# Expert blocks: tokens as the stationary operand, gate and up weights split and moving, the last 32 rows in column groups

## The chip, the cores and the metric

The kernel runs on one core of one Trainium2 chip. Its time is the device time of one execution in microseconds; lower is better. Engines are named as in the profile: PE is TensorE (PEld its weight loads), DVE is VectorE, ACT is ScalarE, POOL is GpSimd, SP is SyncE, and SPq or POOLq are the queues on which SP and POOL issue transfers.

## What is computed

One layer of a decoder for a prompt of 1024 tokens and 8 sample tokens: a combined projection, two kinds of attention, gates, an output projection, and a mixture of experts with 64 experts, of which every token takes 8. The change is in the last part. Cut to that part, the reference is

```python
def swiglu(x, wg, wu, wd):
    return (jax.nn.silu(x @ wg) * (x @ wu)) @ wd

def expert_block(args):
    tok, e = args
    return swiglu(h_pad[tok], w_e_gate[e], w_e_up[e], w_e_down[e])

ys = lax.map(expert_block, (row_tok.reshape(n_blocks, blk), block_e)).reshape(n_rows, D)
out = jnp.zeros((M + 1, D), ys.dtype).at[row_tok].add(ys * row_w[:, None])
```

A model row has 1024 numbers and an expert has 256 hidden units, so gate, up and down weights are 1 MiB each in float32.

## The kernel before

Everything ahead of `phase_experts` (projection, windows, stick-breaking attention, gates, output, routing) is untouched. Routing leaves a table of blocks: each block has 160 slots for rows of one expert, a full 128 and a tail of 32 (`BLK`, `TAIL`). This input gives 66 blocks that hold rows. `phase_experts` walks them in pairs (`U` = 2) in a hardware loop; each engine has its own instruction stream, ordered by hand, and semaphores tie them. Buffers with a leading 2 are used in turn by even and odd blocks (`r = j % 2`).

What each engine does for block j:

- SP (line 2150) loads gate, up and down weights of block j into `w[:, r, 0..2]`. Gate and up wait for `gu_ready` of block j-2, down waits for `y_ready` of block j-2. The order on the queue is gate, up, down of one block, then gate, up, down of the next. So gate and up of block j+1 stand behind down of block j, which waits for `y_ready` of block j-2.
- POOL gathers the 128 rows and the tail (lines 2164, 2165) once PE has turned the rows of block j-2, and scatters the finished rows with an add into memory (lines 2179, 2181) four blocks behind its gathers. The tail's 32 rows of 1024 are moved as 128 quarters of 256.
- PE, in `gate_up(j)`: 32 float32 products into `pG` (line 2230), the weights stationary and the 160 turned tokens of `xT` moving. Between four groups of 8 products it turns the rows of block j+1 with `turn_rows` (lines 2214 and 2217: twice 4 transposes, then 2 for the tail) into three banks of `pX`. Then `down(j-1)`: 12 products of 512 columns into `pY` (line 2247), in which hidden values and down weights have each been split into a rounded high part and the rest, both of type fp32r, and high by high, high by low and low by high are added up; and 8 float32 products for the tail (line 2252), 32 rows at a time side by side in the four column groups of the array, into `pQ`. The last of them gives `y_ready`.
- ACT: high part of the down weights (`w_high`, line 2277), the silu (line 2282), high part of the hidden values (line 2289), then the weighted copies of block j-1 out of PSUM (`put`, lines 2296 and 2297).
- DVE: copies of the turned rows to `xT` (`take_rows`, lines 2320 and 2322), low part of the down weights (`w_low`, line 2330), gate times up (line 2337), low part of the hidden values (line 2340).

The order of PE around the change is three lines:

```python
for j in range(U):
    gate_up(it, j, which != "last" or j < U - 1)
    if which != "first" or j > 0:
        down(it, j - 1)
```

## Time and profile before

| | |
|---|---|
| median of 3 runs | 2480.04 us (2470.74 to 2480.9) |
| the profiled execution | 2480.08 us, its span 2478.3 us |
| expert blocks | from about 1515 us to 2446 us of the span, 66 blocks |
| PE busy | 89% of the span |
| PE's granted clock, mean | 0.929 of 2.4 GHz |

The profile follows one execution. Its time differs from its span by 1.8 us. "Busy" counts an engine's computing instructions; a PE row that reads `L2230 PE MATMUL ... x4224` counts records, of which a float32 product leaves two (64 for the 32 products of a block), an fp32r product and a transpose one. In a timeline, a row starts with the start in us from the span's start and its length, and the brackets at its end tell how long the engine had been idle and what ended that.

### The profile page before, as it was taken

The numbers are of one execution on the slowest core, as the hardware profiler recorded it, in microseconds if no ns is written. First come the engines' busy times: TensorE is split into PE (matmuls) and PEld (weight loads), VectorE is DVE, ScalarE is ACT, GpSimd is POOL, SyncE is SP. The second block draws the span as 40 slices with busy tenths as digits, with TensorE's granted clock in tenths as the row PEclk, the third lists the DMA queues.
The fourth block names the chain that finished last, engine by engine and source line by source line (L and its number), as shares of the span: only waits on it lengthen the run. The fifth ranks groups of instructions, "written<-read, shape, count | busy, mean of one in ns | idle before, by whom it ended". The sixth has DMA issues, their size and how long they took to land. (4 is left out here: it accounts for less than half of the span.)

```text
span 2478.3 us, 36203 instructions
## 1 busy us (share of the span) xinstructions
PE 2199.1 (89%) x13254; PEld 1769.1 (71%) x13254; DVE 1034.4 (42%) x1712; ACT 700.7 (28%) x1173; POOL 805.4 (32%) x784
## 2 busy tenths in 40 slices
PE   7999499879499997999897953999999999999994
PEld 6776467667344446888785623889898989898983
DVE  4576778867344442111232621333333333333331
ACT  6222122145145442111222000233333333233321
POOL 2000033102455550111000173445454544554542
PEclk9999799958699998999998986999999999999997
DMA  6576611064435428883332144899999999999996
GB/s 211 187 238 208 221 43 35 29 193 116 144 111 157 142 68 276 292 293 106 119 128 98 39 121 175 287 325 323 321 320 324 326 319 325 321 324 320 325 311 175
DMA packets 182532, 520.12 MB, mean 210 GB/s; under 512 B 23054, under 2 KB 81864, under 8 KB 155992
## 3 DMA queue, kind: packets, MB, share of 16 engines
q1 hardware_dynamic: 137152, 369.24, 43.5%
q0 software_dynamic: 34912, 89.87, 14.5%
q10 hardware_dynamic: 10368, 59.73, 7.2%
q8 instruction: 57, 0.93, 0.2%
q14 instruction: 43, 0.35, 0.0%
HBM read 442.32 MB, written 124.65 MB: 229 GB/s over the span
## 5 line engine op out<-in xcount | busy, mean ns | idle before, releaser
L2230 PE MATMUL pG_e<-xT,w_e 128*128 128x160 f32 x4224 | 627.3, 302 | 2.1 <-issue 1.3
L2230 PEld LDWEIGHTS pG_e<-xT,w_e 128*128 128x128 f32 x4224 | 586.8, 197 | 29.2 <-issue 27.7
L2330 DVE TENSOR_TENSOR w_e_lo<-w_e,w_e_hi 128x2048 fp32r<-128x2048 f32 x66 | 151.4, 2294 | 341.2 <-ACT w_e_hi L2277 341.2
L564 PE MATMUL pP<-wring,hT_hi 128*128 128x512 f32 (+2 forms) x576 | 228.6, 397 | 44.8 <-DVE wring L500 42.4
L565 PE MATMUL pP<-wring,hT_hi 128*128 128x512 f32 (+2 forms) x576 | 223.6, 388 | 0.0
L566 PE MATMUL pP<-wring,hT_lo 128*128 128x512 f32 (+2 forms) x576 | 223.3, 388 | 0.0
L2277 ACT ACTIVATE w_e_hi<-w_e 128x2048 fp32r<-128x2048 f32 x66 | 126.1, 1911 | 326.8 <-DMA w_e<-in_w_e_down 326.8
L2179 POOL DMA_INDIRECT x_scratch<-y_e,target x66 | 106.8, 1618 | 337.6 <-ACT y_tail L2297 337.6
L2320 DVE COPY xT<-pX 128x512 f32<-128x512 f32 x132 | 90.8, 688 | 228.7 <-PE pX L2214 228.7
L357 POOL TENSOR_TENSOR sqr<-stage 128x512 f32<-128x512 f32 (+1 forms) x27 | 29.0, 1074 | 409.4 <-ACT stage L429 409.4
L564 PEld LDWEIGHTS pP<-wring,hT_hi 128*128 128x128 f32 (+1 forms) x576 | 105.6, 183 | 73.6 <-issue 43.9
L1462 PE MATMUL pG<-hg_hi,wg_hi 128*128 128x344 f32 x384 | 130.2, 339 | 16.6 <-DVE hg_lo L1523 16.6
L429 ACT ACTIVATE stage<-pP 128x512 f32<-128x512 f32 (+3 forms) x72 | 41.1, 571 | 335.6 <-PE pP L566 317.3
L2164 POOL DMA_INDIRECT rows<-h_scratch,index x66 | 111.2, 1684 | 54.4 <-POOL index L2161 51.0
L566 PEld LDWEIGHTS pP<-wring,hT_lo 128*128 128x128 f32 (+1 forms) x576 | 105.3, 183 | 29.0
L2296 ACT ACTIVATE y_e<-pY_e,target 128x1024 f32<-128x1024 f32 x66 | 73.6, 1115 | 181.5 <-DMA x_scratch<-y_tail,target 176.7
L565 PEld LDWEIGHTS pP<-wring,hT_hi 128*128 128x128 f32 (+1 forms) x576 | 105.9, 184 | 26.5
L1464 PE MATMUL pG<-hg_hi,wg_lo 128*128 128x344 f32 x384 | 123.7, 322 | 0.0
L1463 PE MATMUL pG<-hg_lo,wg_hi 128*128 128x344 f32 x384 | 123.7, 322 | 0.0
L1549 POOL TENSOR_TENSOR turned<-halves 128x344 f32<-128x344 f32 x24 | 27.8, 1158 | 263.2 <-DVE halves L1542 263.2
L2181 POOL DMA_INDIRECT x_scratch<-y_tail,target x66 | 104.6, 1585 | 20.1 <-issue 20.1
L750 DVE TENSOR_SCALAR low<-pZ,bias 128x512 f32<-128x512 f32 (+3 forms) x96 | 54.8, 613 | 125.3 <-PE pZ L906 125.2
(279 smaller groups left out, 3901.3 us busy)
## 6 DMA issues: line engine op xcount, KB each, us to landing
w_e<-in_w_e_gate SPq DMA_DIRECT2D x66, 1024.0 KB, 8.4
w_e<-in_w_e_up SPq DMA_DIRECT2D x66, 1024.0 KB, 13.0
w_e<-in_w_e_down SPq DMA_DIRECT2D x66, 1024.0 KB, 6.6
turned<-in_cache_sb_kv SPq DMA_DIRECT2D x128, 256.0 KB, 3.4
vbuf<-in_cache_sb_kv SPq DMA_DIRECT2D x128, 256.0 KB, 3.0
out<-in_cache_win_kv ACTq DMA_DIRECT2D x8, 4094.0 KB
turned<-in_w_in ACTq DMA_DIRECT2D x56, 256.0 KB, 5.8
turned<-in_w_in SPq DMA_DIRECT2D x16, 512.0 KB, 9.3
```

Source lines behind the costliest of these rows:

```text
L564: pe.matmul(pP[:m, i % 4, :w], hi, w_hi(u), start=(c == 0), stop=False)
L565: pe.matmul(pP[:m, i % 4, :w], hi, w_lo(u), start=False, stop=False)
L566: last = pe.matmul(pP[:m, i % 4, :w], lo, w_hi(u), start=False, stop=(c == KC - 1))
L1462: pe.matmul(pG[:, i % 2, k, :NC], w_hi[:, r, c, :], hT_hi[:, c, cols], start=(c == 0), stop=False)
L1463: pe.matmul(pG[:, i % 2, k, :NC], w_hi[:, r, c, :], hT_lo[:, c, cols], start=False, stop=False)
L1464: last = pe.matmul(pG[:, i % 2, k, :NC], w_lo[:, r, c, :], hT_hi[:, c, cols], start=False, stop=(c == KC - 1))
L2164: pool.indirect_dma_start(rows[:, r, :], None, sc["h2"], bass.IndirectOffsetOnAxis(ap=index[:, r, 0:1], axis=0)).then_inc(rows_in[r], 16)
L2179: pool.indirect_dma_start(sc["x2"], bass.IndirectOffsetOnAxis(ap=target[:, r, 0:1], axis=0), y[:, :], None, compute_op=ALU.add).then_inc(y ...
L2181: pool.indirect_dma_start(x2_quarters, bass.IndirectOffsetOnAxis(ap=target[:, r, 1:2], axis=0), y_tail[:, :], None, compute_op=ALU.add).th ...
L2230: last = pe.matmul(pG[:, k, f * BLK:(f + 1) * BLK], wv[:, c, f, :], xT[:, r, c, :], start=(c == 0), stop=(c == KC - 1))
L2277: act.activation(whi[:, r, :], w[:, r, 2, :], ACT.Copy).then_inc(whi_ready, 1)
L2330: dve.tensor_tensor(wlo[:, r, :], w[:, r, 2, :], whi[:, r, :].bitcast(F32), ALU.subtract).then_inc(wlo_ready, 1)
```

## The change

Per block j, in `phase_experts` alone:

- ACT makes a high part of gate and of up (`gu_high`) and of the two halves of the turned rows straight from `pX` (`rows_high`); DVE makes the low parts (`gu_low`, `rows_low`). `xT` is gone.
- `gate_up` is 24 fp32r products of 512 moving columns: for each of 8 pieces of the model dimension, tokens stationary, and the weights of gate and up together moving. It starts once all high and low parts are there. The rows of block j+1 are turned after pieces 1, 3 and 5. `pX` has two banks instead of three; the tail is turned into the bank of the first half, and waits for `rows_low` of the first half of that same block j+1.
- The tail of 32 rows: 8 float32 products of 512 moving columns in the four column groups (`pW`), each group holding the sum over two of the eight pieces. They read the unsplit weights; the last gives `gut_ready`, for which the loads of gate and up two blocks later now wait.
- The hidden values now come out with tokens in the partitions. `turn_hidden(j)`, after `down(j-1)` on PE, turns them with 2 transposes, and folds the four partial sums of the tail while turning it, by 4 products with `fold` (four identities of 32 stacked), into `pH`. High and low parts of the hidden values, and the tail's silu and product, are then made from `pH`.
- The order on ACT and DVE changes: all splits of block j+1 first, then silu and product of block j, the split of down, and the rest.

Core of the diff:

```diff
+        ghi = sb("w_gu_hi", [P, 2, 2, KC, DE], F32R)
+        glo = sb("w_gu_lo", [P, 2, 2, KC, DE], F32R)
...
+        xhi = sb("xT_hi", [P, 2, KC, P], F32R)
+        xlo = sb("xT_lo", [P, 2, KC, P], F32R)
+        xt = sb("xT_tail", [P, 2, KC, TAIL])
+        silu = sb("silu_e", [P, DE])
+        hid = sb("hid_e", [P, NF, P])
+        part = sb("part_tail", [P, 2, NF, P])
...
-        pX = ctx.enter_context(nc.psum_tensor("pX", [P, 3, 512], F32))
-        pG = ctx.enter_context(nc.psum_tensor("pG_e", [P, 2, 512], F32))
+        pX = ctx.enter_context(nc.psum_tensor("pX", [P, 2, 512], F32))
+        pG = ctx.enter_context(nc.psum_tensor("pG_e", [P, 2, DE], F32))
+        pW = ctx.enter_context(nc.psum_tensor("pW_e", [P, 2, DE], F32))
+        pH = ctx.enter_context(nc.psum_tensor("pH_e", [P, 512], F32))
...
+                                if k == 2:
+                                    sp.wait_ge(y_ready, it * U + (j - 1))
+                                else:
+                                    sp.wait_ge(gut_ready, it * U + (j - 1))
...
                     if q == 0:
                         pe.wait_ge(rows_in[r], it * (U * 16) + 32 * (j // 2 + 1))
-                    if seen(it, j, 1):
-                        pe.wait_ge(xT_ready, it * (3 * U) + (3 * (j - 1) + q + 1))
+                        if seen(it, j, 1):
+                            pe.wait_ge(xt_ready, it * U + j)
+                    elif q == 1:
+                        if seen(it, j, 1):
+                            pe.wait_ge(xlo_ready, it * (2 * U) + 2 * j)
+                    else:
...
                 def gate_up(it, j, turn_next):
                     r = j % 2
-                    pe.wait_ge(xT_ready, it * (3 * U) + (3 * j + 3))
+                    pe.wait_ge(xlo_ready, it * (2 * U) + (2 * j + 2))
+                    pe.wait_ge(glo_ready, it * (2 * U) + (2 * j + 2))
                     if seen(it, j, 1):
                         pe.wait_ge(hid_ready, it * U + j)
+                    n = 0
+                    for c in range(KC):
+                        for xs, ws in ((xhi, ghi), (xhi, glo), (xlo, ghi)):
+                            last = pe.matmul(pG[:, :, :], xs[:, r, c, :], ws[:, r, :, c, :], start=(n == 0), stop=(n == 3 * KC - 1))
+                            n += 1
+                        if c == KC - 1:
+                            last.then_inc(gu_ready, 1)
+                        elif turn_next and c in (1, 3, 5):
+                            turn_rows(it, j + 1, c // 2)
+                    pe.wait_ge(xt_ready, it * U + (j + 1))
+                    if seen(it, j, 1):
+                        pe.wait_ge(part_ready, it * U + j)
+                    for m in range(KC // QT):
+                        for q in range(QT):
+                            c = m * QT + q
+                            last = pe.matmul(pW[q * TAIL:(q + 1) * TAIL, :, :], xt[:, r, c, :],
+                                             w[:, r, 0:2, c * DE:(c + 1) * DE], start=(m == 0), stop=(m == KC // QT - 1))
+                    last.then_inc(gut_ready, 1)
+
+                def turn_hidden(it, j):
+
+                    pe.wait_ge(hid_ready, it * U + (j + 1))
+                    pe.wait_ge(part_ready, it * U + (j + 1))
+                    if seen(it, j, 1):
+                        pe.wait_ge(hlo_ready, it * U + j)
+                        pe.wait_ge(hid_t_ready, it * U + j)
+                    for f in range(NF):
+                        pe.transpose(hT[:, f, :], hid[:, f, :], ident[:, :])
                     for k in range(2):
-                        pe.wait_ge(w_in[k][r], it * (U * 8) + 16 * (j // 2 + 1))
                         for f in range(NF):
-                            wv = w[:, r, k, :].rearrange("p (c q f) -> p c f q", c=KC, f=NF)
-                            for c in range(KC):
-                                last = pe.matmul(pG[:, k, f * BLK:(f + 1) * BLK], wv[:, c, f, :], xT[:, r, c, :], start=(c == 0), stop=(c == KC - 1))
-                            if k == 1 and f == NF - 1:
-                                last.then_inc(gu_ready, 1)
-                            elif turn_next:
-                                turn_rows(it, j + 1, 2 * k + f)
+                            last = pe.matmul(gT[:, k, f, :], part[:, k, f, :], fold[:, :], start=True, stop=True)
+                    last.then_inc(hT_psum, 1)
...
+                    pe.wait_ge(hid_t_ready, it * U + (j + 1))
...
                         gate_up(it, j, which != "last" or j < U - 1)
                         if which != "first" or j > 0:
                             down(it, j - 1)
+                        turn_hidden(it, j)
...
+                def gu_high(it, j, k):
+                    r = j % 2
+                    act.wait_ge(w_in[k][r], it * (U * 8) + 16 * (j // 2 + 1))
+                    if seen(it, j, 2):
+                        act.wait_ge(gu_ready, it * U + (j - 1))
+                    act.activation(ghi[:, r, k, :, :].rearrange("p c f -> p (c f)"), w[:, r, k, :], ACT.Copy).then_inc(ghi_ready, 1)
+
+                def rows_high(it, j, q):
+                    r = j % 2
+                    act.wait_ge(x_psum, it * (3 * U) + (3 * j + q + 1))
+                    if seen(it, j, 2):
+                        act.wait_ge(gu_ready, it * U + (j - 1))
+                    act.activation(xhi[:, r, 4 * q:4 * q + 4, :], pX[:, q, :].rearrange("p (c t) -> p c t", t=P), ACT.Copy).then_inc(xhi_ready, 1)
...
                 def hid_high(it, j):
                     r = j % 2
-                    act.wait_ge(hid_ready, it * U + (j + 1))
+                    act.wait_ge(hT_psum, it * U + (j + 1))
                     if seen(it, j, 2):
                         act.wait_ge(y_ready, it * U + (j - 1))
-                    act.activation(hhi[:, r, :, :], hid[:, r, :, :P], ACT.Copy).then_inc(hhi_ready, 1)
+                    act.activation(hhi[:, r, :, :], hT, ACT.Copy).then_inc(hhi_ready, 1)
+                    if seen(it, j, 1):
+                        act.wait_ge(hid_t_ready, it * U + j)
...
                 def body(it, which):
                     for j in range(U):
+                        if which != "last" or j < U - 1:
+                            gu_high(it, j + 1, 0)
+                            rows_high(it, j + 1, 0)
+                            gu_high(it, j + 1, 1)
+                            rows_high(it, j + 1, 1)
+                        gate(it, j)
                         w_high(it, j)
-                        gate(it, j)
-                        hid_high(it, j)
                         if which != "first" or j > 0:
                             put(it, j - 1)
...
+                def gu_low(it, j, k):
                     r = j % 2
-                    dve.wait_ge(x_psum, it * (3 * U) + (3 * j + q + 1))
+                    dve.wait_ge(ghi_ready, it * (2 * U) + (2 * j + k + 1))
                     if seen(it, j, 2):
                         dve.wait_ge(gu_ready, it * U + (j - 1))
-                    if q < 2:
-                        dve.tensor_copy(xT[:, r, 4 * q:4 * q + 4, :P], pX[:, q, :].rearrange("p (c t) -> p c t", t=P)).then_inc(xT_ready, 1)
...
+                def rows_low(it, j, q):
+                    r = j % 2
+                    dve.wait_ge(xhi_ready, it * (2 * U) + (2 * j + q + 1))
+                    if seen(it, j, 2):
+                        dve.wait_ge(gu_ready, it * U + (j - 1))
+                    dve.tensor_tensor(xlo[:, r, 4 * q:4 * q + 4, :], pX[:, q, :].rearrange("p (c t) -> p c t", t=P),
+                                      xhi[:, r, 4 * q:4 * q + 4, :].bitcast(F32), ALU.subtract).then_inc(xlo_ready, 1)
...
                 def gate(it, j):
+                    dve.wait_ge(silu_ready, it * U + (j + 1))
+                    if seen(it, j, 1):
+                        dve.wait_ge(hT_psum, it * U + j)
+                    by_half = lambda ap: ap.rearrange("p (q f) -> p f q", f=NF)
+                    dve.tensor_tensor(hid[:, :, :], by_half(silu[:, :]), by_half(pG[:, 1, :]), ALU.mult).then_inc(hid_ready, 1)
+                    dve.wait_ge(gut_ready, it * U + (j + 1))
+                    dve.tensor_copy(part[:, :, :, :], pW[:, :, :].rearrange("p k (q f) -> p k f q", f=NF)).then_inc(part_ready, 1)
+
...
                 def body(it, which):
                     for j in range(U):
-                        ahead = which != "last" or j < U - 1
-                        if ahead:
-                            take_rows(it, j + 1, 0)
+                        if which != "last" or j < U - 1:
+                            gu_low(it, j + 1, 0)
+                            rows_low(it, j + 1, 0)
+                            gu_low(it, j + 1, 1)
+                            rows_low(it, j + 1, 1)
+                            take_tail(it, j + 1)
+                        gate(it, j)
                         w_low(it, j)
-                        if ahead:
-                            take_rows(it, j + 1, 1)
-                            take_rows(it, j + 1, 2)
-                        gate(it, j)
```

What the change moves, at two places. First PE, in the loop, from the last group of transposes in `gate_up(j)` to the end of `down(j-1)` and what follows. Before:

```order
L2214 MATMUL pX<-ident,rows 128x128 x4
L2230 MATMUL pG_e<-xT,w_e 128x160 x8
L2217 MATMUL pX<-ident,rows_tail 128x128 x2
L2230 MATMUL pG_e<-xT,w_e 128x160 x8
L2242 ISA
L2247 MATMUL pY_e<-w_e_hi,hid_hi 128x512 x2
```

and with the change:

```order
L2239 REGISTER_ALU
L2246 MATMUL pX<-ident,rows_tail 128x128 x2
L2258 MATMUL pG_e<-w_gu_hi,xT_hi 128x512
L2258 MATMUL pG_e<-w_gu_lo,xT_hi 128x512
L2258 MATMUL pG_e<-w_gu_hi,xT_lo 128x512
L2258 MATMUL pG_e<-w_gu_hi,xT_hi 128x512
L2258 MATMUL pG_e<-w_gu_lo,xT_hi 128x512
L2258 MATMUL pG_e<-w_gu_hi,xT_lo 128x512
L2270 MATMUL pW_e<-w_e,xT_tail 32x512 x8
L2294 REGISTER_ALU
L2299 MATMUL pY_e<-w_e_hi,hid_hi 128x512 x2
```

Behind the tail's transposes stand 6 of the 24 products, the 8 tail products, and the whole of `down`. The row of line 2246 is where PE now waits for `rows_low` of block j+1.

Second, DVE in the loop, from the first step for block j+1 to the product of gate and up of block j. Before:

```order
L2320 COPY xT<-pX 128x4x128
L2327 REGISTER_ALU
L2329 REGISTER_ALU
L2330 TENSOR_TENSOR w_e_lo<-w_e,w_e_hi 128x2048
L2316 REGISTER_ALU
L2320 COPY xT<-pX 128x4x128
L2316 REGISTER_ALU
L2322 COPY xT<-pX 128x8x32
L2337 TENSOR_TENSOR hid_e<-silu_e,pG_e 128x320
```

and with the change:

```order
L2407 TENSOR_TENSOR w_gu_lo<-w_e,w_gu_hi 128x2048
L2415 TENSOR_TENSOR xT_lo<-pX,xT_hi 128x512
L2404 REGISTER_ALU
L2407 TENSOR_TENSOR w_gu_lo<-w_e,w_gu_hi 128x2048
L2415 TENSOR_TENSOR xT_lo<-pX,xT_hi 128x512
L2420 ISA
L2423 COPY xT_tail<-pX 128x256
L2434 REGISTER_ALU
L2438 TENSOR_TENSOR hid_e<-silu_e,pG_e 128x256
L2440 COPY part_tail<-pW_e 128x512
```

The step that frees the first bank of `pX` (line 2415, first of two) now stands behind the low part of the gate weights (line 2407, first of two), where before it was a copy that needed the turned rows alone.

## Rows read from the trace of the kernel before

**Rows 1.** The page's head, and the waits of SP's queue from 1600 to 2400 us.

```profile
span 2478.3 us, 36203 instructions
...
SPq L2150 <- PE pQ_e L2252: 642.6, 57, 11.9
```

**Rows 2.** Busy time by stretch: us, PE, PEld, DVE, ACT, POOL, clock, DMA share, GB/s.

```profile
1524.00:1530.00 6.00, 2.39 (x10) 1.99 (x10) 1.71 (x3) 1.06 (x1) 0.18 (x1) 0.50 1.01 418
...
2000.00:2100.00 100.00, 100.00 (x741) 90.14 (x741) 33.90 (x43) 31.21 (x37) 47.23 (x42) 1.00 1.00 324
```

**Rows 3.** The chain that ended last, from 1600 us on: by line, and one piece.

```profile
by line: PE pG_e L2230 61.9%; PE pY_e L2247 19.4%; PE pQ_e L2252 7.0%; PE pX L2214 6.0%; PE pX L2217 1.5%; issue 0.7%; DMA x_scratch<-y_tail,target 0.6%; POOL x_scratch L2181 0.2%; ACT y_e L2296 0.1%; POOL x_scratch L2179 0.1%; ACT y_tail L
...
2009.54 2.80 PE pY_e L2247 x12
```

**Rows 4.** Timeline, one block: start, length, engine, line, what; idle before.

```profile
2013.40 0.33 SPq L2150 DMA_DIRECT2D w_e<-in_w_e_down  x1
...
2014.91 0.34 SPq L2150 DMA_DIRECT2D w_e<-in_w_e_gate  x1
...
2020.65 1.91 ACT L2277 ACTIVATE w_e_hi<-w_e 128x2048 fp32r<-128x2048 f32 x1 [5.10 <-DMA w_e<-in_w_e_down]
...
2022.59 2.29 DVE L2330 TENSOR_TENSOR w_e_lo<-w_e,w_e_hi 128x2048 fp32r<-128x2048 f32 x1 [5.71 <-ACT w_e_hi L2277]
...
2023.08 0.73 PE L2247 MATMUL pY_e<-w_e_hi,hid_hi 128*128 128x512 f32 x2
...
2026.08 0.59 PEld L2252 LDWEIGHTS pQ_e<-w_e,hid_e 128*32 128x32 f32 x16 [0.37 <-issue]
2026.08 1.07 PE L2252 MATMUL pQ_e<-w_e,hid_e 128*32 128x256 f32 x16
...
2027.08 2.45 PE L2230 MATMUL pG_e<-xT,w_e 128*128 128x160 f32 x16
2027.21 0.33 SPq L2150 DMA_DIRECT2D w_e<-in_w_e_down  x1
2028.39 0.33 SPq L2150 DMA_DIRECT2D w_e<-in_w_e_gate  x1
```

**Rows 5.** Loads of the weights, 1600 to 2400 us: count, size, median us to landing.

```profile
w_e<-in_w_e_gate SPq DMA_DIRECT2D x58, 1024.0 KB, 8.4
w_e<-in_w_e_up SPq DMA_DIRECT2D x58, 1024.0 KB, 13.0
...
DMA to landing us min/median/max: 5.7/9.1/14.3
```

**Rows 6.** Groups by line and shape: busy us, mean ns.

```profile
L2320 DVE COPY xT<-pX 128x512 f32<-128x512 f32 x123 | 84.6, 688 | 198.6 <-PE pX L2214 198.6
...
L2217 PE MATMUL pX<-ident,rows_tail 128*128 128x128 f32 x122 | 23.3, 272 | 0.0
```

**Rows 7.** Timeline of PE after two waits in earlier stages: first products, then faster ones.

```profile
253.64 0.55 PE L564 MATMUL pP<-wring,hT_hi 128*128 128x256 f32 x1 [7.02 <-DVE wring L500]
...
257.62 0.28 PE L564 MATMUL pP<-wring,hT_hi 128*128 128x256 f32 x1
...
1220.84 1.19 PE L1646 MATMUL pY<-w_o_hi,mix_hi 128*128 128x512 f32 x2 [8.27 <-DVE w_o_lo L1724]
...
1222.69 1.05 PE L1646 MATMUL pY<-w_o_hi,mix_lo 128*128 128x512 f32 x2
...
1226.95 0.65 PE L1646 MATMUL pY<-w_o_lo,mix_hi 128*128 128x512 f32 x2
```

**Rows 8.** PE busy, its clock, DMA, early and late after the wait of 7.02 us.

```profile
253.00:257.00 4.00, 3.36 (x16) 0.50 0.52 173
258.00:260.00 2.00, 2.00 (x20) 1.00 0.19 29
```

**Rows 9.** Timeline, SP's queue: the loads that follow the first `y_ready`, and the last load.

```profile
1557.12 0.33 SPq L2150 DMA_DIRECT2D w_e<-in_w_e_down  x1
...
2427.80 0.33 SPq L2150 DMA_DIRECT2D w_e<-in_w_e_down  x1
```

More of the change, by code:

```diff
@@ L2122, in phase_experts @@
         gu_ready = sem("e_gu_ready")
+        gut_ready = sem("e_gut_ready")
         silu_ready = sem("e_silu_ready")
         hid_ready = sem("e_hid_ready")
+        part_ready = sem("e_part_ready")
+        hT_psum = sem("e_hT_psum")
         hhi_ready = sem("e_hhi_ready")
+        silu_t_ready = sem("e_silu_t_ready")
         hlo_ready = sem("e_hlo_ready")
+        hid_t_ready = sem("e_hid_t_ready")
         y_ready = sem("e_y_ready")
@@ L2216, in turn_rows @@
                         for c in range(JC):
-                            last = pe.transpose(pX[:, q, c * P:(c + 1) * P], tail[:, r, c * P:(c + 1) * P], ident[:, :])
+                            last = pe.transpose(pX[:, 0, c * P:(c + 1) * P], tail[:, r, c * P:(c + 1) * P], ident[:, :])
                     last.then_inc(x_psum, 1)
@@ L2300, in body @@
                     for j in range(U):
+                        if which != "last" or j < U - 1:
[4 more added lines that the diff above has]
+                        gate(it, j)
                         w_high(it, j)
-                        gate(it, j)
-                        hid_high(it, j)
                         if which != "first" or j > 0:
                             put(it, j - 1)
+                        hid_high(it, j)
+                for k in range(2):
+                    gu_high(0, 0, k)
+                for q in range(2):
+                    rows_high(0, 0, q)
                 body(0, "first")
                 last = load_last(act)
-                with act.Fori(1, last + 1) as it:
+                with act.Fori(1, last) as it:
                     body(it, "middle")
+                body(last, "last")
                 put(last, U - 1)
@@ L2313, in _, with take_tail @@
             def _(dve):
[L2314 removed]
+                dve.tensor_copy(fold[:, :], ident[:, :TAIL]).then_inc(fold_ready, 1)
+                for q in range(1, QT):
+                    dve.wait_ge(fold_ready, q)
+                    dve.tensor_tensor(fold[:, :], fold[:, :], ident[:, q * TAIL:(q + 1) * TAIL], ALU.add).then_inc(fold_ready, 1)
+                def gu_low(it, j, k):
                     r = j % 2
[L2316 removed]
+                    dve.wait_ge(ghi_ready, it * (2 * U) + (2 * j + k + 1))
                     if seen(it, j, 2):
                         dve.wait_ge(gu_ready, it * U + (j - 1))
[L2319 to L2323 removed]
+                    dve.tensor_tensor(glo[:, r, k, :, :].rearrange("p c f -> p (c f)"), w[:, r, k, :],
+                                      ghi[:, r, k, :, :].rearrange("p c f -> p (c f)").bitcast(F32), ALU.subtract).then_inc(glo_ready, 1)
+                def rows_low(it, j, q):
[5 more added lines that the diff above has]
+                                      xhi[:, r, 4 * q:4 * q + 4, :].bitcast(F32), ALU.subtract).then_inc(xlo_ready, 1)
+                def take_tail(it, j):
+                    r = j % 2
+                    dve.wait_ge(x_psum, it * (3 * U) + (3 * j + 3))
+                    if seen(it, j, 2):
+                        dve.wait_ge(gut_ready, it * U + (j - 1))
+                    dve.tensor_copy(xt[:, r, :, :].rearrange("p (q c) t -> p q c t", c=JC),
+                                    pX[:, 0, :JC * P].rearrange("p (c q t) -> p q c t", c=JC, q=QT)).then_inc(xt_ready, 1)
                 def w_low(it, j):
@@ L2352, in _ @@
-                for q in range(3):
-                    take_rows(0, 0, q)
+                        if which != "last" or j < U - 1:
[5 more added lines that the diff above has]
+                        gate(it, j)
+                        w_low(it, j)
+                        hid_low(it, j)
@@ L2354, in _ @@
+                for k in range(2):
+                    gu_low(0, 0, k)
+                for q in range(2):
+                    rows_low(0, 0, q)
+                take_tail(0, 0)
                 body(0, "first")
```

40 lines of the change are left out of this document (23 added, 17 removed).

## The prediction

> **What bounds the kernel now.** I read the busy times by stretch first: in the expert stage PE is busy all the time at its full clock, and the DMA engines are busy too, while DVE and ACT stand at about a third [rows 2]. Then the chain that ended last, which says which of the two full resources decides: from 1600 us on it is PE in more than 95%, `gate_up`'s products alone 61.9%, and transfers come only with the last scatter [rows 3]. Then SP's queue: it waits 642.6 us in 57 blocks for the last tail product of `down`, which is `y_ready` [rows 1], so all loads of a block start together after it. The first load freed by a `y_ready` starts at 1557.12 us, the 63rd after it at 2427.80 us: **13.82 us a block** [rows 9]. The loads have slack inside it: gate lands 8.4 us and up 13.0 us after issue [rows 5], and nothing but float32 products, which need no splitting, waits for them.
>
> **The change on PE.** I count one block.
>
> - Gate and up products: `gate_up` now goes from 2013.27 us (0.13 us before SP's issue at 2013.40) to 2023.08 us, 9.8 us [rows 4], transposes in it. The new ones are of the kind of `down`'s, of which 12 take 2.80 us, 0.233 us each [rows 3]; 24 take 5.6 us. The 10 transposes, 0.1 us apiece in sequence by what is left over, stay at 1.0 us.
> - Tail products: the trace has no column groups of 512 columns. `down`'s 8 of 256 columns take 1.0 us, from 2026.08 to 2027.08 us [rows 4]; twice the columns, 2.0 us. They could be 1.8 if part is fixed, and I add 0.2 us for entering the column groups: 12 products from 2023.08 us end at 2025.88, and the tail products start at 2026.08. Together 2.2.
> - `down` stays at 4.0 us, 2023.08 to 2027.08 us [rows 4].
> - `turn_hidden`, 2 transposes and 4 float32 products with 32 columns: between 0.7 us (a record at the 0.06 us of the tail products) and 1.3 us (a record at the 0.14 us of a gate product, 64 records in 8.8 us).
>
> The sum is 5.6 + 1.0 + 2.2 + 4.0 + 1.3 = 14.1 us with the upper value, 13.3 us with the lower ones. Against 13.8 us, PE by itself gains or loses half a microsecond.
>
> A rule that speaks against the change: ahead of `down`'s tail products the weight path is idle for 0.37 us [rows 4], of which PE shows the 0.2 us above. The Trainium skill, TensorEngine Tiling (Array Packing), Key Properties, says that changing the tiling mode drains TensorE. With two drains of the full 0.37 us for the new tail products the sum would be 0.5 us a block longer, some 34 us in all; the trace shows 0.2 at the entrance, and that stands in the sum.
>
> **The new wait, which decides.** PE turns the tail of block j+1 in the middle of `gate_up(j)`, into the bank that `rows_low` of block j+1 must have read. On DVE that step stands behind `gu_low` of the gate weights of block j+1. So PE stops inside `gate_up(j)` until gate weights of block j+1 are loaded and split. Their load stands on SP's queue behind that of down of block j, which waits for `y_ready(j-2)`. And behind PE's stop are the last 6 products, the tail products and `down(j-1)`, which gives `y_ready(j-1)`. That is a ring of one period; the two buffers don't loosen it. Around it, from `y_ready(j-2)`:
>
> 1. SP issues down after 0.13 us (2027.08 to 2027.21), gate 1.51 or 1.18 us later [rows 4]: 1.5 us in all.
> 2. Gate lands. The trace has 8.4 us in the median, and 5.7 us for the shortest load [rows 5]. Up of the block before and the gathers will be through by then, but the scatter will not. I take the middle, 7.0.
> 3. High part on ACT, low part on DVE: the same shapes as for the down weights, from 2020.65 to 2022.59 + 2.29 = 2024.88 us [rows 4]: 4.2. ACT's high part of the rows lies beside the low part.
> 4. `rows_low`, 512 columns out of PSUM: 0.69 us by `take_rows` [rows 6], 0.7.
> 5. Two transposes: 0.272 us mean [rows 6], overlapping: 0.3.
> 6. Six products: 1.4. Tail products: 2.2. `down(j-1)`: 4.0.
> 7. **The clock.** PE gets to its stop about 6.2 us after `y_ready` (1.3 for `turn_hidden`, 18 products 4.2, 8 transposes 0.8) and goes on at 1.5 + 7.0 + 4.2 + 0.7 = 13.4 us: a wait of 7 us. After one of 7.02 us PE ran at 1.2 GHz from 253.64 to 257.62 us, 4.0 us, and after one of 8.27 us from 1220.84 to 1226.95 us, 6.1 us [rows 7]; the clock was 0.50, then 1.00 [rows 8]. At 1.2 GHz 10 products of 512 columns take 4.27 us, 0.43 us each [rows 7], almost double. 4.0 us at half speed cost 2.0 us; the bounds are 0, if the clock holds, and 3.0.
>
> The sum: 1.5 + 7.0 + 4.2 + 0.7 + 0.3 + 1.4 + 2.2 + 4.0 + 2.0 = **23.3 us a block**.
>
> Another ring does not bind: up lands at latest at about 15 us (13.0 after issue), then high part, low part, `rows_low`, the tail copy, the product and the copy of `pW` (1.9 + 2.4 + 0.7 + 0.4 + 0.5 + 0.7, the small ones estimated from the 0.69 us of 512 columns) give 21.6 us, before the 23.3 at which `turn_hidden` wants them. ACT's and DVE's added work, about 6 and 5 us a block, has room in 23 us and costs only what stands in steps 3 and 4. If the ring became shorter than about 21.6 us, this path would come next. `turn_hidden` itself costs nothing now: its cover is the 7 us wait, and without that it would cost its 1.3 us. The later release of gate and up (`gut_ready`) costs nothing either, as `y_ready` comes after it in SP's order. POOL waits for the tail's transposes, and gathers later in the block, but for rows needed a period later.
>
> What the load would do by a page: the Trainium skill, DMA: Bandwidth & Descriptors, Anatomy of one DMA, fits a transfer as 2.0 us plus its bytes over 436 GB/s. For down and gate together, 2.1 MB, that is 6.8 us from SP's first issue, gate landing at 6.9 us instead of my 8.5; the ring would be 21.7 us and the time by that estimate 2990 us. The trace has 418 GB/s while little but loads runs [rows 2], so near the page's rate, but its loads in the loop took longer, since gathers and scatters share the engines.
>
> Sum for the kernel: the interval between `y_ready(0)` and `y_ready(63)` holds 63 periods, 63 x (23.3 - 13.82) = 597 us more. Before it, block 0 must have gate and up split, and block 1 meets the first stop: some 10 us more, the last two blocks with no stop 2 us. 2480.1 + 597 + 12 = **3089 us**. The profiled execution, 2480.08 us with 1.8 us around its span, is at the median of the runs, so nothing is to be corrected.
>
> **Rivals.**
>
> - *Clock holds.* The stop doesn't lower the clock: 21.3 us a block, 3089 - 126 = 2963 us. Both waits shown speak against it. 7%.
> - *Clock never comes back.* PE stays at 1.2 GHz for all that is behind the stop: 0.6 + 2.6 + 4.4 + 7.3 in steps 5 and 6 for 0.3 + 1.4 + 2.2 + 4.0 and without step 7, 28.3 us a block, 3089 + 315 = 3404 us. Against it: about 10 us of dense work follow the stop, and PE was back after 4.0 and 6.1 us [rows 7]. 6%.
> - *The ends on the other side.* If gate were loaded and split before PE comes to the tail's transposes, the ring is gone and PE's own sum decides; with its lower value of 13.3 us, 0.5 us less in 65 blocks, 2448 us. It decides from the point where gate lands before 6.2 - 4.9 = 1.3 us after `y_ready`, so it would have to be issued before `y_ready`. SP's order excludes that as I read it [rows 1]. 2%. With the upper value of PE's sum, the same gives no change, 1%.
> - *The change doesn't do what it says*, in that column groups of 512 float32 columns don't run side by side: 8 x 0.85 us instead of 2.0, from four passes of 0.21 us; the ring 28 us, 3390 us. The existing tail products run side by side [rows 4]. 4%.
>
> **The numbers.** The ring as summed has 80%. Its range: gate landing after 5.7 us takes off 1.3 us, after 8.4 us adds 1.4; a clock cost of 3.0 adds 1.0; so 22.0 to 25.7 us, 3007 to 3240 us. To leave out no more than 2 in 10 I go down past the first rival, 2963 us, with a load a little below the middle, to 2910 us, and up to 3250. Under 0.5%, 12 us, is what a measurement of this kernel can tell from no change: slower 0.97, within it 0.01, faster 0.02.
>
> **What would show it.** In the profile after: a block every 23 us; PE idle once a block, some 7 us, ahead of the tail's transposes (line 2246), ended by DVE's `xT_lo`; DVE idle until ACT's high part of gate, and ACT idle until the load of gate; clock 0.5 on the products behind the stop, full in `down`; DMA share near 0.6 in place of 1.00; pG's products 0.23 us in the first 18. Wrong would be: PE idle in front of `gate_up`'s first product or of `turn_hidden`, PE busy throughout, or a clock of 1.00 behind the stop.

## The result, and the profile after

| | before | after |
|---|---|---|
| median of 8 runs each | 2475.7 us (2470.74 to 2480.9) | 3113.93 us (3108.61 to 3120.04) |
| the profiled execution | 2480.08 us, span 2478.3 us | 3104.86 us, span 3102.8 us |
| one block | 13.82 us | 23.85 us |
| PE busy, share of the span | 89% | 76% |

The changed kernel takes 1.2575 times as long (95% interval 1.2556 to 1.2593). The forecast was 3089 us, 2910 to 3250.

First the stretch of busy times that answers to [rows 2]. Its columns are the same; the first row is the whole loop, the three others lie in one block: ahead of PE's stop, behind it, and in `down`.

```profile
1600.00:3000.00 1400.00, 961.99 (x5149) 613.09 (x5148) 579.96 (x587) 519.85 (x586) 394.69 (x354) 0.79 0.61 188
2217.00:2222.00 5.00, 5.00 (x27) 3.98 (x26) 0.55 (x2) 0.83 (x4) 3.20 (x2) 1.00 0.92 342
2229.70:2232.50 2.80, 2.80 (x8) 2.07 (x8) 0.80 (x1) 2.40 (x2) 1.18 (x2) 0.50 0.02 3
2236.00:2239.00 3.00, 3.00 (x23) 2.09 (x26) 2.51 (x2) 0.00 (x0) 0.00 (x0) 1.00 0.01 1
```

No engine is busy throughout now: PE has 962 of 1400 us, the DMA engines 61%, DVE 41%. The time lies in waits of one for another, and the waits of the same kernel from 1600 to 2400 us name it. Columns: the waiting engine, its line and what it makes; what it waited for; us in total, times, longest.

```profile
DVE w_gu_lo L2407 <- ACT w_gu_hi L2332: 348.6, 68, 8.8
...
PE pX L2246 <- DVE xT_lo L2415: 250.4, 34, 8.1
...
ACT w_gu_hi L2332 <- DMA w_e<-in_w_e_gate: 230.0, 34, 7.5
```

PE waits once a block (34 times in 800 us), 7.4 us on average, in front of the tail's transposes, for the low part of the rows. DVE waits for ACT, and ACT for the gate weights. The chain of what ended last, from 1700 to 2400 us, agrees: 31.1% of it is a load of gate weights, where [rows 3] had PE in more than 95%.

```profile
by line: DMA w_e<-in_w_e_gate 31.1%; PE pY_e L2299 12.3%; PE pW_e L2270 12.2%; issue 11.3%; PE pG_e L2258 11.0%; ACT w_gu_hi L2332 8.2%; PE pQ_e L2305 4.3%; DVE xT_lo L2415 3.0%; PE pX L2246 2.9%; SPq L2167 1.9%; SPq L2174 1.7%; SPq L2176 0
```

One turn of the ring as a timeline, from one `y_ready` to the next (columns as in [rows 4]):

```profile
2215.96 0.33 SPq L2174 DMA_DIRECT2D w_e<-in_w_e_down  x1
...
2217.14 0.33 SPq L2174 DMA_DIRECT2D w_e<-in_w_e_gate  x1
...
2221.78 0.40 PE L2258 MATMUL pG_e<-w_gu_hi,xT_lo 128*128 128x512 f32 x1
2224.65 1.91 ACT L2332 ACTIVATE w_gu_hi<-w_e 128x2048 fp32r<-128x2048 f32 x1 [6.82 <-DMA w_e<-in_w_e_gate]
2226.46 0.58 ACT L2339 ACTIVATE xT_hi<-pX 128x512 fp32r<-128x512 f32 x1
2226.68 2.29 DVE L2407 TENSOR_TENSOR w_gu_lo<-w_e,w_gu_hi 128x2048 fp32r<-128x2048 f32 x1 [8.21 <-ACT w_gu_hi L2332]
2228.89 0.69 DVE L2415 TENSOR_TENSOR xT_lo<-pX,xT_hi 128x512 fp32r<-128x512 f32 x1
...
2229.63 0.69 PE L2246 MATMUL pX<-ident,rows_tail 128*128 128x128 f32 x2 [7.46 <-DVE xT_lo L2415]
...
2232.81 2.73 PE L2270 MATMUL pW_e<-w_e,xT_tail 128*32 128x512 f32 x16
...
2235.47 0.73 PE L2299 MATMUL pY_e<-w_e_hi,hid_hi 128*128 128x512 f32 x2
...
2238.43 1.07 PE L2305 MATMUL pQ_e<-w_e,hid_tail 128*32 128x256 f32 x16
...
2239.56 0.33 SPq L2174 DMA_DIRECT2D w_e<-in_w_e_down  x1
```

Read from SP's first row: down is issued 0.13 us after `y_ready` (2215.83 us), gate 1.31 us after it; gate lands, is split on ACT and on DVE, the rows' low part follows, and PE goes on at 2229.63 us, 13.80 us after `y_ready`. PE had finished its 18 products at 2222.18 us. Then 6 products, the tail products and `down` take 9.8 us to the next `y_ready`, and SP issues again. The landings, from the DMA issues from 1600 to 2400 us, answer to [rows 5]; the columns are count, size, and median us to landing.

```profile
w_e<-in_w_e_down SPq DMA_DIRECT2D x33, 1024.0 KB, 4.9
w_e<-in_w_e_gate SPq DMA_DIRECT2D x33, 1024.0 KB, 7.3
w_e<-in_w_e_up SPq DMA_DIRECT2D x33, 1024.0 KB, 11.9
```

The whole comes from the loop. The first load freed by a `y_ready` starts at 1549.97 us and the 63rd after it at 3052.50 us, (3052.50 - 1549.97) / 63 = 23.85 us a block against the 13.82 of [rows 9]: 632 us. From the first turned rows of the expert stage to the first `y_ready` it takes 5.6 us longer, and the stages ahead were 12.8 us shorter in this execution than in the one of before. Behind the 63rd it takes 50.3 us to the end, against 50.5 before. 632 + 5.6 - 12.8 - 0.2 is the difference of the spans, 624.5, within 0.1 us.

### The profile page after: what moved, and what is told of

It reads as the page before. It is cut to its first block, busy times and chain, and to the rows that moved or that the text cites. A ratio compares the mean times of both kernels' runs of the same rounds, so it can differ in the third digit from the quotient of the medians.

```text
span 3102.8 us, 35787 instructions
## 1 busy us (share of the span) xinstructions
PE 2356.3 (76%) x12330; PEld 1632.0 (53%) x12330; DVE 1373.7 (44%) x1980; ACT 1004.6 (32%) x1503; POOL 786.6 (25%) x784
## 4 chain that ended last, share of the span: by engine, by line
PE 22%; DMA 16%; issue 6%; ACT 4%; SPq 2%; DVE 2%; DVEq 0%; POOL 0%; ACTq 0%; POOLq 0%
DMA w_e<-in_w_e_gate 15%; PE pY_e L2299 6%; PE pW_e L2270 6%; PE pG_e L2258 6%; ACT w_gu_hi L2332 4%; PE pQ_e L2305 2%; DVE xT_lo L2415 1%; PE pX L2246 1%; SPq L2167 1%; SPq L2174 1%; DMA w_e<-in_w_e_up 0%; DVE w_gu_lo L2407 0%; DMA x_scratch<-y_tail,target 0%; SPq L2176 0%; DVEq L2406 0%
## 5 line engine op out<-in xcount | busy, mean ns | idle before, releaser
L2407 DVE TENSOR_TENSOR w_gu_lo<-w_e,w_gu_hi 128x2048 fp32r<-128x2048 f32 x132 | 302.6, 2293 | 665.8 <-ACT w_gu_hi L2332 665.8
L2332 ACT ACTIVATE w_gu_hi<-w_e 128x2048 fp32r<-128x2048 f32 x132 | 252.1, 1910 | 696.9 <-DMA w_e<-in_w_e_gate 527.8
L2258 PE MATMUL pG_e<-w_gu_hi,xT_hi 128*128 128x512 f32 x528 | 264.8, 501 | 0.0
L2258 PE MATMUL pG_e<-w_gu_hi,xT_lo 128*128 128x512 f32 x528 | 239.1, 453 | 0.0
L2258 PE MATMUL pG_e<-w_gu_lo,xT_hi 128*128 128x512 f32 x528 | 237.4, 450 | 0.0
L2270 PE MATMUL pW_e<-w_e,xT_tail 128*32 128x512 f32 x1056 | 192.6, 869 | 0.0
L564 PEld LDWEIGHTS pP<-wring,hT_hi 128*128 128x128 f32 (+1 forms) x576 | 105.5, 183 | 71.0 <-issue 41.4
L2258 PEld LDWEIGHTS pG_e<-w_gu_hi,xT_lo 128*128 128x128 f32 x528 | 117.6, 223 | 30.2
L2189 POOL DMA_INDIRECT rows_tail<-h_scratch,index x66 | 124.3, 1884 | 20.8 <-issue 20.8
L2258 PEld LDWEIGHTS pG_e<-w_gu_lo,xT_hi 128*128 128x128 f32 x528 | 118.8, 225 | 15.3
```

The lines of the kernel that those rows point to most:

```text
L564: pe.matmul(pP[:m, i % 4, :w], hi, w_hi(u), start=(c == 0), stop=False)
L2189: pool.indirect_dma_start(tail[:, r, :], None, h2_quarters, bass.IndirectOffsetOnAxis(ap=index[:, r, 1:2], axis=0)).then_inc(rows_in[r], 16)
L2258: last = pe.matmul(pG[:, :, :], xs[:, r, c, :], ws[:, r, :, c, :], start=(n == 0), stop=(n == 3 * KC - 1))
L2270: last = pe.matmul(pW[q * TAIL:(q + 1) * TAIL, :, :], xt[:, r, c, :], w[:, r, 0:2, c * DE:(c + 1) * DE], start=(m == 0), stop=(m == KC // ...
L2332: act.activation(ghi[:, r, k, :, :].rearrange("p c f -> p (c f)"), w[:, r, k, :], ACT.Copy).then_inc(ghi_ready, 1)
L2407: dve.tensor_tensor(glo[:, r, k, :, :].rearrange("p c f -> p (c f)"), w[:, r, k, :], ghi[:, r, k, :, :].rearrange("p c f -> p (c f)").bitc ...
```

## The experiments

Two theories stand against each other in most of them. The **ring**: the step on the path is the gate weights, from `y_ready` over their load and split to the bank of `pX`, and PE's own work is as long as before. The rival: PE's own work, or DVE's and ACT's added work, or the DMA engines, set the 24 us, and the stop only shows it. All runs but one are edits of the changed kernel. A block's length is the mean over the loop, from the loads of down on SP's queue, as above; ratios are to the kernel before.

### Rows first

ACT and DVE take the high and low parts of the turned rows and the tail's copy ahead of the weights' parts, so that the bank comes free without the gate weights.

```diff
@@ ACT
-    gu_high(it, j + 1, 0)
     rows_high(it, j + 1, 0)
-    gu_high(it, j + 1, 1)
     rows_high(it, j + 1, 1)
+    gu_high(it, j + 1, 0)
+    gu_high(it, j + 1, 1)
@@ DVE
-    gu_low(it, j + 1, 0)
     rows_low(it, j + 1, 0)
-    gu_low(it, j + 1, 1)
     rows_low(it, j + 1, 1)
     take_tail(it, j + 1)
+    gu_low(it, j + 1, 0)
+    gu_low(it, j + 1, 1)
```

> Only the order on ACT and DVE is changed: both halves of the turned rows of block j+1 are split (and the tail copied, on DVE) before the gate and up weights of that block. PE's tail transposes then wait for no load. Ring theory (the bank read by rows_low, standing behind the split of gate, holds PE): the stop inside gate_up goes, and the next thing to be late is the first product of gate_up(j+1), which needs up of block j+1. From y_ready(j-2): up lands at 13.8 us (1.44 + 0.43 + 11.9, the changed kernel's rows), high and low part 4.3, product and copy of pW 1.1, turn_hidden 1.1, gate_up 9.0, down 4.0: 33.3 us for two blocks, 16.7 us a block in place of 23.85; time 3114 - 63 x 7.2 = 2660 us, within 2600 and 2730. Rival (PE is held by late weights in any case, or its own work has grown): the period stays above 22 us, time above 3000 us, with the idle time moved to the first product of gate_up.

Measured: 2726.72 us, ratio 1.101 (1.0978 to 1.1042). The stop inside `gate_up` is gone. What is late next is up: its split lies ahead of `gate(j)` on DVE, for whose product `turn_hidden` waits. SP's downs and the new wait, in the timeline:

```profile
1985.45 0.33 SPq L2174 DMA_DIRECT2D w_e<-in_w_e_down  x1
...
1999.16 0.33 SPq L2174 DMA_DIRECT2D w_e<-in_w_e_down  x1
...
2004.35 0.66 PE L2282 MATMUL pH_e<-ident,hid_e 128*128 128x128 f32 x2 [5.25 <-DVE hid_e L2438]
...
2021.60 0.33 SPq L2174 DMA_DIRECT2D w_e<-in_w_e_down  x1
...
2035.31 0.33 SPq L2174 DMA_DIRECT2D w_e<-in_w_e_down  x1
```

The blocks alternate, 13.71 and 22.44 us here. 17.6 us a block over the loop are 0.9 more than expected, 1.8 in a pair. Half of that is the slow clock, which the stop brings again: after 5.25 us of it the granted clock was 0.50 from 2004.40 to 2011.00 us, and `turn_hidden` took 2.0 us instead of 1.1. The other half is not taken apart. So the link through the bank was worth 6.3 us a block of the 10, and a second wait, behind up, took its place.

### Loads of gate and up first

SP issues gate and up of block j+1 as soon as `gut_ready` of block j-1 allows, ahead of down of block j, whose wait is `y_ready`.

```diff
-    for k in (0, 1, 2): load k of block j
+    gate and up of block j+1     (wait for gut_ready of block j-1)
+    down of block j              (waits for y_ready of block j-2)
```

> Only SP's order is changed: gate and up of block j+1 are issued before down of block j, so they wait for gut_ready(j-1) alone and have no load ahead of them; ACT, DVE and PE as in the changed kernel, the bank's wait included. Ring theory: gate is issued 4.0 us before y_ready instead of 1.4 us after it and lands 5 us later instead of 7.4. The ring is then from gut_ready to gut_ready: issue 0.2, landing 5.2, split 4.3, rows_low 0.75, tail transposes 0.3, 6 products 1.4, tail products 2.1: 14.3 us, close to PE's own sum of 13.9, with the clock at 1.00. With the later path over up: 14.5 to 16 us a block; time about 3114 - 63 x 9 = 2547 us, within 2500 and 2620. Rival (the order of the splits alone matters, loads are not the point): no more than 3 us a block, above 2900 us.

Measured: 2568.51 us, ratio 1.0372 (1.0341 to 1.0402), 15.3 us a block, granted clock 1.00 from 1700 to 2300 us. Of PE's stop 1.3 us a block is left in the waits from 1700 to 2200 us:

```profile
PE pX L2251 <- DVE xT_lo L2420: 43.7, 33, 1.9
```

With the same work on every engine, the order of one queue takes off 8.6 of the 10 us. Gate's load now starts 3.7 us ahead of `y_ready` (1995.95 and 1999.64 us in one block).

### Down last, but gate still behind `y_ready`

The order of the run before, with one more wait: gate and up too start only at `y_ready`. This tells whether it was the place in the queue or the earlier release that helped.

```diff
+    sp.wait_ge(y_ready, it * U + (j - 1))
     gate and up of block j+1
     down of block j
```

> SP waits for y_ready(j-2) as before, but then issues gate and up of block j+1 first and down of block j after them. It takes from the ring what gate loses behind the load of down, and leaves the tie to y_ready. Ring theory: gate is issued about 0.6 us after y_ready instead of 1.44, and lands like the first of a group, 4.9 us after issue, instead of 7.3 to 7.4: 3.2 us less, 20.6 us a block, time 3114 - 63 x 3.2 = 2912 us (2880 to 2950). Difference to the run with the loads ahead of the wait: what the tie to y_ready costs. Rival (the load isn't in the ring): 3114 us.

Measured: 2902.1 us, ratio 1.1719 (1.1681 to 1.1756), 20.4 us a block where 20.6 were expected. Gate, now first, landed after 4.9 us instead of 7.3, and was issued 0.92 us after `y_ready` (1987.03 and 1987.95 us in one block) instead of 1.5 in the mean: 3.0 of the 3.4 us that the period lost. The other 0.4 lies behind PE's stop, which is shorter now (4.5 us in the mean): from the tail's transposes to `y_ready` it takes 9.7 us against 10.1. The larger part, 20.4 to 15.3, is the release by `gut_ready`, which opens the circle through `y_ready`.

### The stop filled with products

PE does 56 products of 256 columns into a spare part of the bank of `pQ` in front of its wait, so it stands still for a moment only. Their results are used by nothing.

```diff
                     else:
+                        if seen(it, j, 3):
+                            pe.wait_ge(y_copied, it * (2 * U) + 2 * (j - 2))
+                            for _ in range(56):
+                                pe.matmul(pQ[:, QW:], xhi[:, (j + 1) % 2, 0, :], ghi[:, (j + 1) % 2, 0, 0, :], start=True, stop=True)
                         pe.wait_ge(xlo_ready, it * (2 * U) + (2 * j + 1))
```

> As the changed kernel, but PE does 56 products of 256 columns of no use (into the unused half of pQ) inside the stop ahead of the tail's transposes, some 6.4 us of the 7.4. They need nothing that isn't there, so the ring is the same; only PE's clock should stay at 2.4 GHz behind the stop. Clock theory: the six products go from 0.43 to 0.233 us each, and the tail products from 2.4 to 2.0 us; the ring becomes 1.8 us shorter (1.4 to 2.2), 22.0 us a block, time 3114 - 63 x 1.8 = 3000 us (2975 to 3025). Rival (products behind the stop are slow for another reason, such as loads that share memory with them): no change, 3114 us, or slower.

Measured: 2976.41 us, ratio 1.2019 (1.1953 to 1.2084), 21.63 us a block. Three rows of PE's timeline, the products in the stop and what follows them:

```profile
2211.03 6.51 PE L2242 MATMUL pQ_e<-w_gu_hi,xT_hi 128*128 128x256 f32 x56
2218.45 0.44 PE L2250 MATMUL pX<-ident,rows_tail 128*128 128x128 f32 x2 [0.91 <-DVE xT_lo L2419]
...
2220.21 1.92 PE L2274 MATMUL pW_e<-w_e,xT_tail 128*32 128x512 f32 x16
```

Its busy times by stretch show the granted clock at 0.99, where the changed kernel has 0.79:

```profile
1700.00:2300.00 600.00, 568.05 (x3992) 443.47 (x3985) 270.98 (x278) 240.33 (x278) 190.72 (x167) 0.99 0.67 206
```

More work on PE made the kernel 138 us faster. From the tail's transposes to `y_ready` it now takes 7.7 us in the mean of 63, against 10.1 after the change: **2.4 us a block is the clock's part**, and 2.2 of them show in the period. It also says that PE's own length is not what counts there: 6.5 us of added products cost nothing.

### Both orders

The rows' parts early and the loads early: ACT and DVE take both parts of the rows (and DVE the tail's copy) ahead of gate's and up's, as in the first run, and SP issues the loads as in the second.

```diff
@@ DVE, and ACT likewise, as in the first run; SP as in the second
-    gu_low(it, j + 1, 0)
     rows_low(it, j + 1, 0)
-    gu_low(it, j + 1, 1)
     rows_low(it, j + 1, 1)
     take_tail(it, j + 1)
+    gu_low(it, j + 1, 0)
+    gu_low(it, j + 1, 1)
```

> Both repairs at once: on SP gate and up of block j+1 ahead of down of block j; on ACT and DVE the turned rows of block j+1 split (and the tail copied) before its weights. By the run with the loads first, PE's own sum at full clock is turn_hidden 1.1 + 18 products and 8 transposes 5.1 + tail transposes and 6 products 1.75 + tail products 1.85 + down 3.95 = 13.75 us, and no wait is left that is longer: low part of up ends some 15.4 us after gut_ready, product and copy of pW 16.5, wanted at 17.8. Ring theory: 13.8 to 14.2 us a block with PE busy throughout, time 2475 to 2505 us, so at best level with the kernel before. Rival (two full resources hurt each other: at 13.8 us a block the loads have to come at the DMA engines' full rate, with splits behind them): 14.5 us or more, above 2520 us.

Measured: 2472.47 us against 2476.4 of the kernel before, ratio 0.9987 (0.9975 to 1.0), level with it and just under the range of 2475 to 2505 us. Busy times of this kernel, and PE's timeline from one group of tail products to the next:

```profile
1700.00:2300.00 600.00, 599.87 (x3853) 414.13 (x3846) 432.54 (x438) 379.85 (x439) 428.59 (x263) 1.00 1.00 325
```

```profile
2000.83 1.92 PE L2275 MATMUL pW_e<-w_e,xT_tail 128*32 128x512 f32 x16
2002.68 0.73 PE L2304 MATMUL pY_e<-w_e_hi,hid_hi 128*128 128x512 f32 x2
...
2006.63 0.44 PE L2287 MATMUL pH_e<-ident,hid_e 128*128 128x128 f32 x2
...
2007.72 0.48 PE L2263 MATMUL pG_e<-w_gu_hi,xT_hi 128*128 128x512 f32 x1
...
2014.54 1.92 PE L2275 MATMUL pW_e<-w_e,xT_tail 128*32 128x512 f32 x16
```

PE is busy throughout, at its full clock. The period is 2014.54 - 2000.83 = 13.71 us: 1.85 for the tail products, 3.95 for `down`, 1.09 for `turn_hidden`, 6.82 for the 24 products with their 10 transposes and the entrance to the column groups. So the new way of computing needs as much of PE as the old one, and all of the 638 us of the change were order.

### The kernel before with less on PE

Is the old kernel bound by PE alone? The four products of `down` that take the low part of the hidden values with the high part of the weights are left out (0.93 us of PE).

```diff
-    for ht, wt in ((hhi, whi), (hhi, wlo), (hlo, whi)):
+    for ht, wt in ((hhi, whi), (hhi, wlo)):
```

> The kernel before (not the changed one) with the 4 products of low hidden part by high down weights left out, so this part of the sum is missing; nothing else is touched. It takes 4 x 0.233 = 0.93 us of PE's time from a block, so it says what a PE that is faster by as much would give, at the same traffic. If PE alone is the bound: 12.9 us a block, 2478 - 65 x 0.93 = 2418 us. If the DMA engines, at a busy share of 1.00, are as much of a bound: no change, 2470 to 2485 us. In between: the floor that the traffic sets.

Measured: 2427.35 us, ratio 0.9798 (0.9774 to 0.9822), 13.12 us a block. The period fell by 0.70 of the 0.93 us. PE was then busy 588.55 of 600 us, so at about 13.1 us PE is no longer the only bound. The DMA engines show a share of 1.02 at 339 GB/s, but what PE waits for is DVE's product (waits from 1700 to 2300 us, and one of them in the timeline):

```profile
PE pG_e L2230 <- DVE hid_e L2337: 11.2, 18, 1.4
...
1986.73 0.33 SPq L2150 DMA_DIRECT2D w_e<-in_w_e_down  x1
...
1995.26 1.91 ACT L2277 ACTIVATE w_e_hi<-w_e 128x2048 fp32r<-128x2048 f32 x1 [5.18 <-DMA w_e<-in_w_e_down]
...
2000.95 0.54 PE L2230 MATMUL pG_e<-xT,w_e 128*128 128x160 f32 x2 [1.40 <-DVE hid_e L2337]
```

On DVE that product stands behind the low part of down, whose load SP issues at `y_ready`. So a second ring, through the load of down, lies 0.7 us under the old kernel's period. Whether a less busy DMA would shorten it is not shown.

### The same cut in the version with both orders

```diff
@@ both orders, and
-    for ht, wt in ((hhi, whi), (hhi, wlo), (hlo, whi)):
+    for ht, wt in ((hhi, whi), (hhi, wlo)):
```

> The kernel with both orders repaired, with the 4 products of low hidden part by high down weights left out, as in the run on the kernel before. PE's sum is 12.8 us a block. That run stopped at 13.1 us a block, the floor of loads, gathers and scatters. If the splits of gate and up need no more of the loads than the float32 design did, the same floor shows: 13.1 us, 2472 - 63 x 0.6 = 2434 us (2420 to 2445). If the splits behind the loads (ACT and DVE busy 9 and 10 us of 13, and each load needed some 6 us earlier) set a floor of their own, it is above 13.4 us and 2450 us.

Measured: 2458.02 us, ratio 0.9926 (0.991 to 0.9943), 13.48 us a block. Here the cut gives 0.2 of the 0.93 us. PE was busy 580.86 of 600 us, and part of its idle time is a small wait ahead of `turn_hidden` (waits from 1700 to 2300 us):

```profile
PE pH_e L2287 <- issue: 12.4, 43, 0.6
...
PEld pH_e L2287 <- DVE hid_e L2443: 31.0, 42, 1.0
```

So the split design has a floor of its own above the 13.1 us. The row of the weight loads names DVE's product, which stands behind the low parts of gate and up. But the chain that ended last in this stretch runs largely over POOL's gathers and scatters, and no run took either path apart.

### One more DVE instruction, inside the ring and outside of it

Both are the changed kernel with one copy of a low part more, written to a buffer that nobody reads: once for gate, ahead of the rows' low part, once for down, on the same engine and of the same length.

```diff
@@ first run, in gu_low, for k == 0
+    dve.tensor_tensor(spare[:, r, :], w[:, r, k, :], ghi[:, r, k, :, :] ..., ALU.subtract)
@@ second run, in w_low
+    dve.tensor_tensor(spare[:, r, :], w[:, r, 2, :], whi[:, r, :].bitcast(F32), ALU.subtract)
```

> The changed kernel, with the low part of the gate weights computed twice on DVE (the first time into a spare tile): 2.29 us more DVE work a block, right ahead of rows_low. DVE is busy for under half of the stage. Ring theory: it is in the ring, so all of it shows: 26.1 us a block, time 3114 + 63 x 2.29 = 3258 us (3240 to 3290, the upper end if the longer stop lengthens the slow clock). Rival (loads and queues alone set the period, DVE has time to spare): 3114 us.

> The same extra instruction on the same engine at another place: the low part of the down weights computed twice. In the profile of the changed kernel DVE then waits 3 us for hid_high, and down needs the result 15 us later, so it is off the ring: 3114 us, within 3095 and 3130. If DVE's load as such mattered, it would be as long as the run with the gate weights doubled.

Measured: 3226.34 us, ratio 1.3038 (1.3011 to 1.3064), 25.57 us a block, and 3111.41 us, ratio 1.2573 (1.2548 to 1.2598), the time of the changed kernel. The added instruction in each, by the groups of 1600 to 2400 us:

```profile
L2409 DVE TENSOR_TENSOR spare<-w_e,w_gu_hi 128x2048 fp32r<-128x2048 f32 x32 | 73.4, 2292 | 258.7 <-ACT w_gu_hi L2333 258.7
```

```profile
L2432 DVE TENSOR_TENSOR spare<-w_e,w_e_hi 128x2048 fp32r<-128x2048 f32 x34 | 77.6, 2282 | 0.0
```

The same 2.29 us cost 1.7 us a block in one place and nothing in the other, so DVE's added load as such is no cause. The first result missed its range at the lower end, with 1.7 instead of 2.29. From `y_ready` to the tail's transposes it takes 2.1 us longer, as a ring wants; from there to the next `y_ready` 0.4 us less than in the changed kernel. There the slow stretch was shorter in about every second block: two in a row in this run have the tail products at 3.04 and 2.06 us, and over the loop they take 2.5 us in the mean against 2.9. Why the clock comes back earlier is open.

## Why the prediction held

The likeliest case came in, with every sign it had named: a block every 24 us, the stop of 7 us ahead of line 2246, ACT behind the load and DVE behind ACT, the clock 0.50 behind the stop and 1.00 in `down`, the DMA share 0.61. By its own steps:

| step | forecast | measured |
|---|---|---|
| 1 to 4, `y_ready` to the tail's transposes | 13.4 us | 13.76 us (63 blocks) |
| of these, landing of gate | 7.0 us | 7.3 us |
| 5 and 6 at full clock | 7.9 us | 7.7 us (stop filled) |
| 7, the clock | 2.0 us | 2.4 us |
| the ring | 23.3 us | 23.85 us |
| ahead of the loop | 10 us | 5.6 us |

- **Bound before.** That PE decided, and that transfers had slack, held: less work on PE made the old kernel faster at once. But the prediction named no limit close behind, and said that nothing but products which need no splitting waits for gate and up. The load of down does have splits behind it, and its ring stopped the gain after 0.7 us.
- **PE's sum.** 13.3 to 14.1 us, measured 13.71 with both orders. The tail products came out at 1.85 us with their share of the entrance in the 24 products' time; 2.0 plus 0.2 had been taken. `turn_hidden` measured 1.09, inside its 0.7 to 1.3.
- **Entering the column groups.** The price taken from [rows 4], 0.2 us at the entrance and none at the exit, fits: in the run with both orders the last product starts at 2014.21 us, so at 0.23 us it ends at 2014.44, and the tail products start 0.1 us later. PE's sum would be 0.5 us longer with two full drains of 0.37 us. That changing the tiling mode drains TensorE is what the Trainium skill, TensorEngine Tiling (Array Packing), Key Properties, says, without a price; the trace doesn't show two such drains on PE.
- **Landing of gate.** It took 7.3 us, between the 5.7 and 8.4 of [rows 5], and gate was there 8.7 us after `y_ready` where 8.5 had been taken. The estimate from the fit in the Trainium skill, DMA: Bandwidth & Descriptors, Anatomy of one DMA, was 6.9 us for two megabytes; this trace has 1.8 us more, and shows down, the first of the three, at 4.9 us. The Trainium skill states that fit for transfers on GpSimd's path, and these are issued by SP.
- **The clock.** Taken as 2.0 from the products of [rows 7], measured 2.4 by the filled stop. It is the largest of the ring's mis-sized terms.
- **The start and the end.** I had 10 us for the start, and it was 5.6; 2 us for the last two blocks, and they took 0.2 less than before.
- **The other ring,** over up, was put at 21.6 us from `y_ready` to `turn_hidden`. In the run with the rows first, where PE does wait for it, it took 19.0 us (1985.32 to 2004.35 us), with some 1.1 us of the rows' work moved out of it. That it didn't bind is right, its length was too long.

The ring was short by 0.55 us, 0.36 ahead of the tail's transposes and 0.19 behind them, where 0.4 too little for the clock met 0.2 too much for the work. Over 63 blocks this is 35 us; the start and the end give 7 back. So the change costs 637 us by the trace where 609 were forecast, and the medians differ by 638.

The rivals: a clock that holds is excluded by the row of 0.50, one that never returns by the row of `down` at 1.00; column groups that don't run side by side by 1.9 us for 8 products. The one that ended on the other side can be made: with both orders PE's transposes no longer wait for gate, and PE's sum decides. It gives no gain, since that sum is 13.71 and not 13.3.

What stays open: why the clock comes back sooner in some blocks, what sets the 13.48 us of the split design with less on PE, and whether a third bank for the tail's transposes would do what the order of ACT and DVE did. That last one was not tried.

## What to carry to other kernels

When a change puts a buffer's release behind a step that waits for a load, follow the load back to what frees its own buffer: if that comes after the waiting engine's stop, it is a ring, and one turn of it is the period, whatever the number of buffers. Count such a turn before counting the work; here the work was level within 1%, and the ring cost 26%. To test for one, add the same instruction inside and outside of it; here it cost 1.7 us a block inside and nothing outside.

## What the runs showed of the hardware

- The slow clock behind like stops lasts differently long. Five blocks in a row of the changed kernel have the same 8 tail products at these lengths, behind stops of 6.7 to 7.5 us:

```profile
2186.84 1.92 PE L2270 MATMUL pW_e<-w_e,xT_tail 128*32 128x512 f32 x16
...
2209.51 2.43 PE L2270 MATMUL pW_e<-w_e,xT_tail 128*32 128x512 f32 x16
...
2232.81 2.73 PE L2270 MATMUL pW_e<-w_e,xT_tail 128*32 128x512 f32 x16
...
2256.48 2.84 PE L2270 MATMUL pW_e<-w_e,xT_tail 128*32 128x512 f32 x16
...
2279.92 3.06 PE L2270 MATMUL pW_e<-w_e,xT_tail 128*32 128x512 f32 x16
```

  What differs is how much of the slow stretch is left when these products start. The granted clock was back at 2186.70, 2210.59, 2234.49, 2258.38 and 2282.28 us, so they begin behind its return in the first block and 1.1, 1.7, 1.9 and 2.4 us ahead of it in the others; what sets the moment of the return is not shown. The third block by stretch, before and behind the return:

```profile
2224.30:2234.40 10.10, 4.77 (x16) 2.53 (x20) 5.59 (x4) 6.28 (x6) 2.80 (x3) 0.50 0.62 158
2234.50:2248.10 13.60, 11.31 (x76) 7.87 (x68) 4.19 (x7) 2.47 (x5) 3.74 (x4) 1.00 0.59 196
```

- Products whose results nobody needs made a kernel 4.4% faster, by keeping the clock up through a stop (2976.41 against 3113.93 us).
- The same 1 MiB load on one queue landed after 4.9 us as the first of three, 7.3 as the second and 11.9 as the third while the DMA engines were 61% busy; with both orders, at a share of 1.00, gate took 6.7, up 9.7 and down 9.6 us.
